# Last expert pass handed to the tokens by TensorE through a table of gates

## The diff under test

The last pass leaves the loop and gets code of its own. Its three tiles go through w2 as one block of 96 rows and two halves of 512 columns, and its rows are no longer stored to the table. GpSimd gathers the other passes' rows once those are stored, that is during the last pass, and VectorE adds them, gated, to the tokens. A table of gates (96 rows by 264 tokens, built on VectorE between passes 1 and 2) is transposed and multiplied by the last pass's rows on TensorE, on top of the tokens, in PSUM; the layer norm reads PSUM. The 8 sample tokens are summed in four column strips of 256, their statistics are folded over the strips by one small matmul, and they are stored by four DMAs. The table of ScalarE's square root is loaded after the last silu. Semaphore and view declarations, and the splitting of `one_pass` on TensorE into `gate_up`, `turn_hidden` and the rest, are left out below.

```diff
--- before.py
+++ after.py
@@ tiles @@
+        spare = flat(xw)
+        fold4 = spare[:, 0:P]
+        share = spare[:, 144:144 + 3 * CAP].rearrange("p (t s) -> p t s", t=3)
+        lbase, lslot, lsum = spare[:, 440:441], spare[:, 460:463], spare[:, 482:485]
+        lrel, lin, lrank, lgate, ggate = (spare[:, a:a + 6].rearrange("p (k t) -> p k t", k=2)
+                                          for a in (442, 448, 454, 464, 472))
+        lfin = spare[:, 500:516]
+        sgate = spare[0:8, 520:584].rearrange("p (k s) -> p k s", k=2)
+        lgb = spare[:, 584:1096].rearrange("p (a n) -> p a n", a=2)
+        shareT = spare[0:CAP, 1100:1100 + 288]
+        ys = spare[:, 1400:1656]
+        hTl = flat(hT)[:, 4096:4096 + 8 * CAP].rearrange("p (h j s) -> p h j s", h=2, j=4)
+        olast = flat(yT)[0:CAP, 0:D]
@@ sync @@
-            for t in range(3):
+            for t in range(2):
                 sp.wait_ge(final_ready, t + 1)
-                if t < 2:
-                    sp.dma_start(y_p[0, P * t:P * t + P, :], res[:, t, 0, :]).then_inc(y_stored, 16)
-                else:
-                    sp.dma_start(y_s[:, 0, :], res[0:8, t, 0, :]).then_inc(y_stored, 16)
-            for stored, n in ((even_stored, 3), (state_stored, 1), (kv_stored, 6), (y_stored, 3)):
+                sp.dma_start(y_p[0, P * t:P * t + P, :], res[:, t, 0, :]).then_inc(y_stored, 16)
+            sp.wait_ge(final_ready, 3)
+            for j in range(4):
+                sp.dma_start(y_s[:, 0, 256 * j:256 * j + 256], ys[32 * j:32 * j + 8, :]).then_inc(y_stored, 16)
+            for stored, n in ((even_stored, 3), (state_stored, 1), (kv_stored, 6), (y_stored, 6)):
@@ gpsimd @@
+            pool.dma_start(fold4, c_comb[:, NE:NE + P]).then_inc(gb_in, 16)
+            for a, v in enumerate((ln2_g, ln2_b)):
+                for j in range(4):
+                    pool.dma_start(lgb[32 * j:32 * j + 32, a, :],
+                                   v[1:2, 256 * j:256 * j + 256].to_broadcast([32, 256])).then_inc(gb_in, 16)
...
+            with pool.Fori(5, many + 5) as i:
                 one_pass(i, 3)
-            pool.wait_ge(rows_stored, 96 + 64 * n)
+            pool.wait_ge(rows_stored, 96 + 64 * (many + 5))
             pool.sem_inc(passes_stored, 1)
@@ tensor @@
+            def last_pass(i):
+
+                gate_up(i, 3)
+                pe.wait_ge(o_free, tiles_at(i))
+                turn_hidden(i, 3, 0)
+                turn_hidden(i, 3, 1)
+                pe.wait_ge(sel_ready, 4)
+                for t in range(3):
+                    m = P if t < 2 else 8
+                    mm = pe.transpose(ps[0][0:CAP, P * t:P * t + m], share[0:m, t, :], square[0:m, 0, 0:m])
+                mm.then_inc(sel_done, 1)
+                turn_hidden(i, 3, 2)
+
+                def down(m, half):
+                    return pe.matmul(ps[4 + half][0:CAP, :], hTl[:, m % 2, m // 2, :],
+                                     moe_slab(4 + m // 4)[:, m % 4, 512 * half:512 * half + 512],
+                                     start=(m == 0), stop=(m == KD - 1))
+
+                def bank_of(t, half):
+                    return ps[2 * t + half][:, :]
+
+                def own_sum(t):
+                    for half in range(2):
+                        pe.matmul(bank_of(t, half), ident, xrow[:, t, 512 * half:512 * half + 512], start=True, stop=False)
+
+                def last_sum(t):
+                    for half in range(2):
+                        mm = pe.matmul(bank_of(t, half), shareT[:, P * t:P * t + P], olast[:, 512 * half:512 * half + 512],
+                                       start=False, stop=True)
+                    mm.then_inc(sum_done, 1)
+
+                pe.wait_ge(h_copied, tiles_at(i) + 3)
+                arrived(4)
+                for m in range(4):
+                    for half in range(2):
+                        mm = down(m, half)
+                mm.then_inc(m_used, 1)
+                arrived(5)
+                for half in range(2):
+                    for m in range(4, KD):
+                        mm = down(m, half)
+                    mm.then_inc(w2_done, 1)
+                pe.wait_ge(sel_copied, 3)
+                pe.wait_ge(own_ready, 1)
+                own_sum(0)
+                pe.wait_ge(o_free, tiles_at(i) + 2)
+                last_sum(0)
+
+                pe.wait_ge(gb_in, 208)
+                for n, (lhs, rows) in enumerate(((square[0:8, 0, 0:32], xrow[0:8, 2, :]), (sgate[:, 0, :], res[0:8, 2, 0, :]),
+                                                 (sgate[:, 1, :], res[0:8, 2, 1, :]), (shareT[:, 2 * P:2 * P + 32], olast))):
+                    if n == 1:
+                        pe.wait_ge(res_in[2], 32)
+                    for j in range(4):
+                        mm = pe.matmul(ps[6][32 * j:32 * j + 32, 0:256], lhs, rows[:, 256 * j:256 * j + 256],
+                                       start=(n == 0), stop=(n == 3))
+                mm.then_inc(sum_done, 1)
+                pe.wait_ge(own_ready, 2)
+                own_sum(1)
+                last_sum(1)
+                pe.wait_ge(lpart, 1)
+                pe.matmul(ps[7][:, 16:18], fold4, lfin[:, 6:8], start=True, stop=True).then_inc(lfold, 1)
...
+            with pe.Fori(5, many + 5) as i:
                 for s in range(NSLOT):
                     loads[s].enter(i - 5, 32 if s < 4 else 16)
                 one_pass(i, 3, CAP)
                 for s in range(NSLOT):
-                    loads[s].leave(n - 5)
+                    loads[s].leave(many)
+            last_pass(many + 5)
@@ scalar @@
+            silus_of(many + 5, 3)
+            act.activation(tstd, eps[:, 0:1].to_broadcast([P, 3]), ACT.Sqrt)
+            base = tiles_at(many + 5)
             for t in range(3):
-                m = P if t < 2 else 8
+                act.wait_ge(h_t, base + t + 1)
+                act.copy(hTl[:, :, :, 32 * t:32 * t + 32],
+                         ps[(3, 7, 3)[t]][:, 0:256].rearrange("p (h j s) -> p h j s", h=2, j=4)).then_inc(h_copied, 1)
+            act.wait_ge(sel_done, 3)
+            act.copy(shareT[:, 0:T], ps[0][0:CAP, 0:T]).then_inc(sel_copied, 1)
+            act.wait_ge(rows_stored, 96 + 64 * (many + 5))
+            for half in range(2):
+                act.wait_ge(w2_done, base + half + 1)
+                act.copy(olast[:, 512 * half:512 * half + 512], ps[4 + half][0:CAP, :]).then_inc(o_free, 1)
+            for t in range(2):
                 act.wait_ge(fvar, t + 1)
-                act.activation(fin[0:m, t, 14:15], fin[0:m, t, 13:14], ACT.Sqrt, bias=eps[0:m, 0:1]).then_inc(fstd, 1)
+                act.activation(fin[:, t, 14:15], fin[:, t, 13:14], ACT.Sqrt, bias=eps[:, 0:1]).then_inc(fstd, 1)
+            act.wait_ge(fvar, 3)
+            act.activation(lfin[:, 10:11], lfin[:, 9:10], ACT.Sqrt, scale=-1.0, bias=eps[:, 0:1]).then_inc(fstd, 1)
@@ vector, between passes 1 and 2 @@
+            link(V.tensor_scalar(lbase, over_p[:, 15:16], float(CAP), float(CAP * (NE - 1) + WIDE - CAP), ALU.mult, ALU.add))
+            link(V.tensor_scalar(lrel, rowf[:], lbase, 1.0, ALU.subtract, ALU.add))
+            link(V.tensor_scalar(lin, lrel, 1.0, None, ALU.is_ge))
+            mark(V.tensor_tensor(lrank, lrel, lin, ALU.mult))
+            link(V.tensor_tensor(lgate, gate[:, 2:4, :], lin, ALU.mult))
+            mark(V.tensor_tensor(lslot, lrank[:, 0, :], lrank[:, 1, :], ALU.add))
+            mark(V.memset(shareT[:, T:288], 0.0))
+            mark(V.tensor_tensor(ggate, gate[:, 2:4, :], lgate, ALU.subtract))
+            link(V.tensor_tensor(lsum, lgate[:, 0, :], lgate[:, 1, :], ALU.add))
+            for k in range(2):
+                mark(V.tensor_scalar(sgate[:, k, :], square[0:8, 0, 0:32], ggate[0:8, k, 2:3], None, ALU.mult))
+            for t in range(3):
+                V.tensor_scalar(share[:, t, :], iotac[:], lslot[:, t:t + 1], lsum[:, t:t + 1],
+                                ALU.is_equal, ALU.mult).then_inc(sel_ready, 1)
@@ vector, the tail @@
+            def own(t):
+                a, b = res[:, t, 0, :], res[:, t, 1, :]
+                dve.wait_ge(res_in[t], 32)
+                then(V.scalar_tensor_tensor(out=a, in0=a, scalar=ggate[:, 0, t:t + 1], in1=xrow[:, t, :],
+                                            op0=ALU.mult, op1=ALU.add))
+                V.scalar_tensor_tensor(out=xrow[:, t, :], in0=b, scalar=ggate[:, 1, t:t + 1], in1=a,
+                                       op0=ALU.mult, op1=ALU.add).then_inc(own_ready, 1)
             def centre(t):
-                m = P if t < 2 else 8
-                a, b = res[0:m, t, 0, :], res[0:m, t, 1, :]
-                dve.wait_ge(res_in[t], 32)
-                then(V.scalar_tensor_tensor(out=a, in0=a, scalar=gate[0:m, 2, t:t + 1], in1=xrow[0:m, t, :],
-                                            op0=ALU.mult, op1=ALU.add))
-                then(V.scalar_tensor_tensor(out=a, in0=b, scalar=gate[0:m, 3, t:t + 1], in1=a,
```

(136 more changed lines are left out.)

## The computation

```python
def moe_swiglu(x, wr, br, w1, w3, w2):
    logits = (x @ wr).astype(jnp.float32) + br.astype(jnp.float32)
    top_val, top_idx = lax.top_k(logits, TOP_K)
    gates = jax.nn.softmax(top_val, axis=-1)
    combine = jnp.einsum('btk,btke->bte', gates, jax.nn.one_hot(top_idx, N_EXPERTS, dtype=jnp.float32))
    y = jnp.zeros_like(x)
    for e in range(N_EXPERTS):
        h = jax.nn.silu(x @ w1[e]) * (x @ w3[e])
        y = y + (combine[..., e:e + 1].astype(x.dtype) * h) @ w2[e]
    return y

xp = deepnorm(xp, moe_swiglu(xp, *mw), ln2_g[layer], ln2_b[layer])   # layer_norm(ALPHA * x + f, g, b)
xs = deepnorm(xs, moe_swiglu(xs, *mw), ln2_g[layer], ln2_b[layer])
```

## Baseline

| | |
|---|---|
| median of 3 runs | 886.46 us (884.26 to 886.6) |
| the profiled execution's own time | 885.64 us |
| its span in the trace | 884.1 us |
| granted TensorE clock, mean | 0.965 |
| busy: TensorE, VectorE, ScalarE, GpSimd | 815.8, 252.5, 138.2, 97.5 us |
| chain that ended last: TensorE, VectorE, DMA | 74%, 7%, 6% |

### Profiler output for the unedited kernel

The page is one execution under the profiler, slowest core; times in us unless marked ns, Lnnn a source line. Parts: engine busy times, 40 slices in busy tenths (PEclk is TensorE's granted clock), DMA queues, the critical chain, the costliest instruction groups (busy, mean ns, idle before and its releaser), DMA issues.

```text
span 884.1 us, 13944 instructions
## 1 busy us (share of the span) xinstructions
PE 815.8 (92%) x5939; PEld 561.8 (64%) x5939; DVE 252.5 (29%) x700; ACT 138.2 (16%) x338; POOL 97.5 (11%) x142
## 2 busy tenths in 40 slices
PE   6999999999999999999988979989987999999930
PEld 5888878888888888867766666855333354334320
DVE  2173215000000000164586741275011021102118
ACT  0020113000000111131226651130000010000000
POOL 4300300000000000031312400011111011000030
PEclk9999999999999999999997979999999999999985
DMA  9799622538230148894214643948999999999931
GB/s 289 257 385 371 232 94 95 186 101 256 78 119 1 60 146 269 168 241 107 78 47 131 234 208 129 406 179 334 395 410 394 408 393 396 410 395 394 385 108 71
DMA packets 106553, 206.84 MB, mean 234 GB/s; under 512 B 23470, under 2 KB 60698, under 8 KB 105476
## 3 DMA queue, kind: packets, MB, share of 16 engines
q1 hardware_dynamic: 93492, 166.68, 53.4%
q0 software_dynamic: 9376, 32.80, 10.7%
q10 hardware_dynamic: 3632, 6.59, 2.1%
HBM read 192.97 MB, written 13.08 MB: 233 GB/s over the span
## 4 chain that ended last, share of the span: by engine, by line
PE 74%; SPq 9%; DVE 7%; DMA 6%; issue 2%; ACT 1%; POOL 0%; POOLq 0%; DVEq 0%; ACTq 0%
PE ps L652 45%; PE ps L1234 9%; SPq L341 8%; PE ps L1220 5%; DMA slot<-moe_w 5%; PE ps L703 2%; PE ps L1039 1%; PE ps L982 1%; PE ps L1055 1%; PE ps L990 1%; PE ps L1008 1%; PE ps L865 1%; PE ps L1022 1%; DMA scr<-r_rows,rowk 1%; DMA scr<-x_prompt 1%
## 5 line engine op out<-in xcount | busy, mean ns | idle before, releaser
L1234 PE MATMUL ps<-slot,hT 128*32 128x512 f32 x1408 | 155.2, 597 | 8.2 <-DMA slot<-moe_w 6.9
L652 PE MATMUL ps<-rw,slot 128*128 128x264 f32 x640 | 142.6, 385 | 0.0
L652 PEld LDWEIGHTS ps<-rw,slot 128*128 128x128 f32 x640 | 120.8, 189 | 21.7
L652 PE MATMUL ps<-xw,slot 128*128 128x264 f32 x512 | 121.0, 392 | 0.8 <-issue 0.8
L1234 PEld LDWEIGHTS ps<-slot,hT 128*32 128x32 f32 x1408 | 49.8, 111 | 108.9 <-issue 96.2
L652 PEld LDWEIGHTS ps<-xw,slot 128*128 128x128 f32 x512 | 97.3, 192 | 19.6 <-issue 2.3
L1220 PE MATMUL ps<-slot,hT 128*32 128x256 f32 x1408 | 79.1, 380 | 0.7 <-DMA slot<-moe_w 0.7
L652 PE MATMUL ps<-hT,slot 128*128 128x264 f32 x352 | 79.8, 386 | 0.0
L652 PEld LDWEIGHTS ps<-hT,slot 128*128 128x128 f32 x352 | 66.3, 190 | 10.9
L1220 PEld LDWEIGHTS ps<-slot,hT 128*32 128x32 f32 x1408 | 44.2, 110 | 30.8 <-DMA slot<-moe_w 1.2
L652 PE MATMUL ps<-yT,slot 128*128 128x264 f32 x256 | 59.4, 388 | 0.5 <-DVE yT L1955 0.5
(11 more groups left out here) (420 smaller groups left out, 795.4 us busy)
## 6 DMA issues: line engine op xcount, KB each, us to landing
slot<-moe_w SPq DMA_DIRECT2D x64, 1024.0 KB, 19.4
slot<-moe_w SPq DMA_DIRECT2D x16, 2048.0 KB, 23.4
slot<-ffn_w SPq DMA_DIRECT2D x22, 1024.0 KB, 8.3
slot<-ffn_w SPq DMA_DIRECT2D x8, 1408.0 KB, 6.8
slot<-w_in_even SPq DMA_DIRECT2D x4, 2048.0 KB, 14.6
r_rows<-silu ACTq DMA_DIRECT2D x1, 6144.0 KB, 31.0
slot<-w_out_even SPq DMA_DIRECT2D x2, 2048.0 KB, 24.0
slot<-w_in_odd SPq DMA_DIRECT2D x2, 2048.0 KB, 12.1
```

The costliest lines, as they stand in the source:

```text
L652: mm = pe.matmul(out, lhs(k), rhs(k), start=(k == 0), stop=(k == n - 1))
L1234: mm = pe.matmul(ps[t][32 * j:32 * j + 32, :].rearrange("p (w n) -> p w n", w=2), xgT[:, cap * k + 32 * t:cap * k + 32 * t + 32], moe_slab ...
```

## A guess before measuring

One chain from the last pass bounds the end: w2 to 853.5 us, token matmuls to 856.9, VectorE to 869, stores to 872.3; 2.5 us of contention makes the span 874.8. Predicted time 877.0 us, range 872 to 882.

## On the chip

The edit saved 0.73% of the run time.

| | before | after |
|---|---|---|
| median | 886.46 us (883.19 to 886.88, 5 runs) | 879.25 us (877.05 to 880.37, 5 runs) |
| ratio, 95% interval | | 0.9927 [0.9903, 0.9951] |
| span of the profiled execution | 884.1 us | 877.5 us |
| mean granted TensorE clock | 0.965 | 0.977 |

The change makes the kernel faster by 0.7%, 7.2 us, where 9.5 us were forecast. The page of the kernel after has the old w2 line (1220, now 1263) with one pass less in it, 1216 records for 1408, and TensorE busy for 829.9 us instead of 815.8. The busy time went up, and the kernel got faster.

The account below looks back on a forecast made before the run.

Parts of the forecast that it names:

- The store and the gather leave the chain: Between the last w2 matmul and VectorE's first addition: the change takes this 12.5 us off the chain that sets the end.
- VectorE's tail: After the token sums: 20.13 us busy loses about 9; VectorE needs 12 us for two tiles and the strips, to 869.
- From the first token sum on TensorE to that statistic: After w2 ends at 853.5 us: four matmuls onto the tokens end at 856.9, when VectorE's tail begins.
- w2 as one block of 96 rows: Last pass's w2 on TensorE: sixteen matmuls of 512 columns take 13.8 us, against 10.8 us for three tiles.
- The clock: TensorE's clock falls to 0.50 waiting for w2; w2 and 7 us of sums take twice as long, about 897 us; slower 0.04.
- The gathers' contention: In the full DMA stretch: 2 MB of gathers, 5 us of transfers, of which 2.5 us reach TensorE through late weight slots.
- The table load and the copies ahead of w2: Ahead of w2: a 1.28 us square-root table load precedes the hidden-row copies; w2 starts about 2.4 us later, near 839.8.
- the last stores: At the end, after VectorE finishes at 869 us: four small stores and their landing end it near 872.3.

## Afterwards

### Why the prediction was right, and which of its terms were off

**The main cause.** The kernel is faster because the gather of the other passes' rows runs during the last pass instead of behind it. With the gather alone put back behind the last pass's w2, and all else of the change kept, the kernel took 887.66 us, no faster than before (ratio 1.0018 [1.0000, 1.0037]). With it started as soon as the hidden rows were copied, it took 874.58 us (0.9880 [0.9857, 0.9902]). The place of the gather is worth 13.1 us. Where the change puts it, beside the last pass's weights, it gives 4.2 us of that back, and the kernel takes 879.25 us. The rest of the change gives and takes about equally: without the early gather, the store that is gone and VectorE's shorter tail were paid for by a later end of w2 and by the sums on TensorE.

**The store and the gather leave the chain, 12.5 us.** Right. In the trace before, 12.5 us lay between the last w2 matmul and the first addition. Now VectorE adds the gathered rows to both token tiles between 839.9 and 847.1 us, under w2.

**VectorE's tail, 12 us instead of about 20.** Near: 11.4 us from the first norm statistic at 863.23 us to the last operation's end at 874.7, against 20.8 us before. No run undid the column strips of the sample tokens alone, so their share of it is not shown. From the first token sum on TensorE to that statistic it took 3.6 us (forecast 3.4).

**w2 as one block of 96 rows, 13.8 us for 10.8.** The size was right where nothing disturbed it: up to the next matmul it took 13.8 us with the gathers held back until the hidden rows were copied, and 13.7 with eight unused matmuls keeping TensorE busy ahead of w2. In the changed kernel it was 15.3.

**The clock, named as the strongest way to a slower kernel.** The mechanism happened and its size was wrong. The forecast for that case was that w2 and the sums would all run at half clock, to 897 us. After idle times of 1.4 and 2.4 us the granted clock was 0.50 (1.2 GHz) for about the first 3 us of w2, and came back to 1.00 (2.4 GHz) while TensorE worked. With the clock kept at 1.00 by the unused matmuls, w2 was 1.6 us shorter, so about that was lost. The Trainium skill, "TensorE: Matmul & The Clock Gate", section "What's actually happening", says that activity releases the throttle. By that rule the loss ends while w2 runs instead of lasting to the end, and the trace agrees: 0.50 from 844 to 847 us, 1.00 from 848.

**The gathers' contention, 2.5 us.** This is a term of the sum that was mis-sized. The prediction had 2 MB of gathers enter a full DMA stretch and expected 2.5 us of the 5 to reach TensorE. Holding the gathers back until the hidden rows were copied removed 4.2 us: 0.8 of longer waits in w1 and w3, 1.9 ahead of w2, where the weights of slot 4 arrived last, and the 1.5 of the clock. The wait terms alone, 2.7, are near the forecast; the clock's fall was counted as a separate unlikely case and not as what follows from the wait. The Trainium skill, "DMA: Bandwidth & Descriptors", section "SWDGE vs HWDGE vs iDMA", says that each DMA engine takes turns between the queues that feed it. By that, loads and gathers slow each other, and the traces agree: with both in flight the gathers landed in 11.9 us instead of 4.3 and the 2 MB loads in 30.7 instead of 24.4, while DMA moved 411 GB/s from 824 to 840 us, no more than with no gathers in flight before the change (412, from 817 to 830 us).

**The table load and the copies ahead of w2, 2.4 us.** Right within 0.3: where slot 4 was not late, w2 started 4.97 us after the last pass's first silu, against 2.83 before (834.57 to 837.40 us). In the changed kernel this wait was hidden behind the longer one for slot 4.

**What the prediction left out.** It had nothing for the part of the change that runs 230 us ahead of the tail. The kernel reached the last pass but one 2.2 us late. Of this 0.7 us was there ahead of the changed work, and is within the scatter of traces: the first silu of pass 0 starts between 611.4 and 613.1 us in the five traces with the change. The other 1.5 us came between passes 0 and 6. With the nine small loads issued earlier, from 584.7 us on, in a stretch in which DMA's share was 0.01 without them, passes 0 to 6 took 187.5 us instead of the 189.9 to 190.3 us of the four traces that have them behind 602 us. So the delay went with the loads. The kernel before, without any of them, took 188.8 us; why the run that moved them is 1.3 us below that is not shown. They carry only 0.3 MB, but they were issued into a stretch in which the expert weights fill the DMA and every pass waits for them. How much of this is kept to the end is open: 2.1 us in the two traces, but the time of that run, 877.16 us, is not clearly below 879.25.

**The sum.** The forecast span was 874.8 us and the measured one 877.5. The late arrival at the last pass but one adds 2.2 us, and the contention with the clock 1.7 (4.2 for 2.5). The copies (2.1 for 2.4), VectorE's tail (11.4 for 12) and the last stores (2.8 for 3.3) take back 1.4. The remaining 0.2 us is the time from the first token sum to the first statistic (3.6 for 3.4). That makes the 2.7 us. The misses are of either sign and partly cancel.

### What to carry to other kernels

A transfer taken off the end of a chain has to go somewhere: look at what fills the DMA where it will land, and start it as late as its reader allows, not as early as its data allow. Here the kernel was 13.1 us faster with the six gathers started beside w2 than with them behind it, and 4.2 of these were lost when they started 15 us sooner, beside the weights that w2 needs. Price a new TensorE wait together with the slower matmuls behind it, and look for the small loads of a change as well, also those far from the stretch that the change is about.

### What the runs showed of the hardware

- Idle times of 1.4 and 0.5 us ahead of w2 left the granted clock at 1.00; 1.4 and 2.4 us brought it to 0.50 for about 3 us. It happened again in the kernel with the small loads early (1.4 and 2.55 us of idle time, w2 15.5 us up to the next matmul). Eight matmuls with unused results in those waits kept it at 1.00, and w2 went from 15.3 to 13.7 us.
- After a longer idle time, 10.45 us, the first four records of the token sums took 3.75 us instead of 1.88, with a granted clock of 0.50 from 864 to 868 us, and the path from the first token matmul to the first norm statistic 6.1 us instead of 3.6.
- Nine DMAs of 32 to 64 KB, issued beside a full weight stream, delayed TensorE's work: from pass 0 to pass 2 it took 54.1 to 54.6 us with them there, 52.1 us with them issued 18 to 20 us sooner, and 52.9 us in the kernel before, which has none of them.
- ScalarE's switch from the silu to the square root cost 1.28 us of table load with no further gap: the silu ended at 839.53 us, the load ran from 839.54, and the next function started at 840.84.
